# GpSimd instead of VectorE computes the low halves of eight of a mixer's fifteen weight slots

### What is the reference?

```python
for l in range(2):
    x = x + 0.5 * swiglu(rms_norm(x, ffn1_norm[l]), ...)
    h = rms_norm(x, mix_norm[l])
    pa, pb, pc, pd = jnp.split(h @ w_in[l], IN_SPLITS, axis=-1)   # 1024 x 2464
    ya = neighbourhood_mixer(pa, ...)   # group A
    yb = mla_mixer(pb, ...)             # B: two latents, an up-projection, rope
    yc = diff_mixer(pc, ...)            # C
    yd = gqa_mixer(pd, ...)             # D
    x = x + jnp.concatenate([ya, yb, yc, yd], axis=-1) @ w_out[l]
    x = x + 0.5 * swiglu(rms_norm(x, ffn2_norm[l]), ...)
    x = rms_norm(x, final_norm[l])
# second block: one layer with its own projections, two attentions, gates
```

### Which lines change?

GpSimd makes the low half of the slots of six projections (4, 5, 2, 9, 7, 8) and of two output slots (A and B), in both layers, with the same instruction. It does so at the place in `ORDER` where VectorE did, between its own roots and copies, which stay in order. A second semaphore counts its slots; those who wait for a low half wait for the one that fits. VectorE keeps the other slots.

```diff
+POOL_STEPS = [("proj", 4), ("proj", 5), ("proj", 2), ("proj", 9), ("proj", 7), ("proj", 8), ("wout", "A"), ("wout", "B")]
+POOL_SLOTS = sorted(SLOT_OF[step] for step in POOL_STEPS)
...
+        def wait_low(eng, r, l, i=None):
+
+            if r < 1 and l:
+                r, l = r + SLOTS, l - 1
+            if l < L and r in POOL_SLOTS:
+                eng.wait_ge(lo_pool, pool_no(r, l))
+            else:
+                n = RING + number_of(r, l) - (pool_no(r, l) if l < L else pool_no(0, L))
+                eng.wait_ge(lo_set, n if i is None else i * (2 * RING) + n)
...
             def load(slot_view, src, r, l, i=None):
-                sp.wait_ge(lo_set, number_of(r, l, i))
+                wait_low(sp, r - RING, l, i)
...
             def look_ahead(r, l, i=None):
 
-                rest_of_slot(r + 2, l, i)
+                if r + 2 not in POOL_SLOTS or l == L:
+                    rest_of_slot(r + 2, l, i)
...
+            def rest_of_slot(r, l):
+                w = slot_width(r)
+                pool.wait_ge(hi_set, number_of(r, l))
+                pool.tensor_tensor(w_lo[r % RING][:, 0:w], raw[r % RING][:, 0:w], w_hi[r % RING][:, 0:w].bitcast(F32),
+                                   ALU.subtract).then_inc(lo_pool, 1)
...
-                root_x(3 * l + 1)
-                for name in ROOTS:
+                for step in ORDER:
+                    kind, name = step
+                    if step in MIX_SLOTS and SLOT_OF[step] + 2 in POOL_SLOTS:
+                        rest_of_slot(SLOT_OF[step] + 2, l)
+                    if step == ORDER[0]:
+                        root_x(3 * l + 1)
+                    if kind != "norm":
+                        continue
                     if name == "B":
                         f = pj1[l][("proj", 4)]
```

More of the change, by code:

```diff
@@ L225, in build @@
         hi_set = sem("hi_set")
-        lo_set = sem("lo_set")
+        lo_set, lo_pool = sem("lo_set"), sem("lo_pool")
         slot_begun = sem("slot_begun")
@@ L317, in number_of, with pool_no @@
             return l * SLOTS + r if i is None else l * SLOTS + i * (2 * RING) + r
+        def pool_no(r, l):
+            return l * len(POOL_SLOTS) + sum(p <= r for p in POOL_SLOTS)
+        def wait_low(eng, r, l, i=None):
[6 more added lines that the diff above has]
+                eng.wait_ge(lo_set, n if i is None else i * (2 * RING) + n)
         def loads(r, l, i=None):
@@ L439, in slot @@
             def slot(r, l, i=None, chunks=DC, n=256):
-                pe.wait_ge(lo_set, number_of(r, l, i) + RING)
+                wait_low(pe, r, l, i)
                 return weights(r, chunks, n)
@@ L494, in weights_ready @@
                     elif hv == 0 and k == 6 or hv and k == 0:
-                        pe.wait_ge(lo_set, number_of(r, l) + RING)
+                        wait_low(pe, r, l)
                 def pairs(g, k):
@@ L671, in _ @@
                         wait_tr_done(pe, tr_[("latent", 0)], 2)
-                        pe.wait_ge(lo_set, number_of(UP_AT, l) + RING)
+                        wait_low(pe, UP_AT, l)
                         up = [w[UP_AT % RING] for w in (w_hi, w_lo)]
```

### What does the profiler show before the change?

The page is one execution under the profiler, slowest core; times in us unless marked ns, Lnnn a source line. Parts: engine busy times, 40 slices in busy tenths (PEclk is TensorE's granted clock), DMA queues, the critical chain, the costliest instruction groups (busy, mean ns, idle before and its releaser), DMA issues.

```text
span 1334.9 us, 24675 instructions
## 1 busy us (share of the span) xinstructions
PE 1268.9 (95%) x10500; PEld 1243.0 (93%) x10500; DVE 867.8 (65%) x979; ACT 642.3 (48%) x850; POOL 80.4 (6%) x57
## 2 busy tenths in 40 slices
PE   6999999977999999999999996999999999899997
PEld 6999999967999999999999985899999999899896
DVE  5765677875666666876667786485666654547665
ACT  5433356844443334533336764453333554756542
POOL 1110011210000000000010320000000000000000
PEclk9999999975999999999999995899999999999999
DMA  8876665320466655566665530256665555325542
GB/s 283 231 213 209 199 201 178 102 89 1 158 200 198 197 192 189 168 203 200 195 213 148 175 115 13 69 185 199 197 197 194 189 166 187 98 65 159 171 147 108
DMA packets 169513, 220.33 MB, mean 165 GB/s; under 512 B 5280, under 2 KB 152480, under 8 KB 169312
## 3 DMA queue, kind: packets, MB, share of 16 engines
q1 hardware_dynamic: 165680, 213.66, 50.0%
q0 software_dynamic: 2080, 2.48, 1.0%
q10 hardware_dynamic: 1680, 3.13, 0.7%
HBM read 218.15 MB, written 3.42 MB: 166 GB/s over the span
## 4 chain that ended last, share of the span: by engine, by line
PE 81%; DVE 10%; ACT 5%; issue 2%; DMA 1%; SPq 0%; POOLq 0%; POOL 0%; DVEq 0%; ACTq 0%
PE pj L433 11%; PE pj L436 11%; PE pj L437 11%; PE acc L436 8%; PE acc L433 8%; PE acc L437 8%; PE tr L433 5%; PE tr L436 5%; PE tr L437 5%; PE acc L616 4%; ACT probs L994 2%; DVE w_lo L1186 2%; ACT w_hi L875 1%; PE tr L608 1%; PE acc L596 1%
## 5 line engine op out<-in xcount | busy, mean ns | idle before, releaser
L1186 DVE TENSOR_TENSOR w_lo<-raw,w_hi 128x2048 fp32r<-128x2048 f32 (+2 forms) x206 | 459.3, 2230 | 236.8 <-ACT w_hi L875 235.6
L875 ACT ACTIVATE w_hi<-raw 128x2048 fp32r<-128x2048 f32 (+2 forms) x206 | 381.1, 1854 | 395.1 <-PE pj L433 140.5
L433 PE MATMUL pj<-hT_hi,w_hi 128*128 128x256 f32 x992 | 277.2, 279 | 5.5 <-DVE scratch L1559 3.1
L436 PE MATMUL pj<-hT_lo,w_hi 128*128 128x256 f32 x992 | 275.6, 278 | 0.0
L437 PE MATMUL pj<-hT_hi,w_lo 128*128 128x256 f32 x992 | 275.6, 278 | 0.0
L437 PE MATMUL acc<-act_hi,w_lo 128*128 128x256 f32 x704 | 194.3, 276 | 0.0
L436 PE MATMUL acc<-act_lo,w_hi 128*128 128x256 f32 x704 | 194.3, 276 | 0.0
L433 PE MATMUL acc<-act_hi,w_hi 128*128 128x256 f32 x704 | 194.3, 276 | 0.0
L433 PEld LDWEIGHTS pj<-hT_hi,w_hi 128*128 128x128 f32 x992 | 187.3, 189 | 6.9 <-DVE scratch L1559 3.5
L436 PEld LDWEIGHTS pj<-hT_lo,w_hi 128*128 128x128 f32 x992 | 187.4, 189 | 0.0
L437 PEld LDWEIGHTS pj<-hT_hi,w_lo 128*128 128x128 f32 x992 | 187.1, 189 | 0.0
(11 more groups left out here) (213 smaller groups left out, 2016.3 us busy)
## 6 DMA issues: line engine op xcount, KB each, us to landing
raw<-in_w_in SPq DMA_DIRECT2D x47, 1024.0 KB, 5.3
raw<-in_ffn_w_up SPq DMA_DIRECT2D x44, 1024.0 KB, 5.3
raw<-in_ffn_w_down SPq DMA_DIRECT2D x44, 1024.0 KB, 5.0
raw<-in_ffn_w_gate SPq DMA_DIRECT2D x43, 1024.0 KB, 5.4
raw<-in_w_out SPq DMA_DIRECT2D x12, 1024.0 KB, 5.0
raw<-in_w_proj_a SPq DMA_DIRECT2D x4, 512.0 KB, 3.5
raw<-in_w_proj_b SPq DMA_DIRECT2D x4, 512.0 KB, 4.0
raw<-in_w_proj_c SPq DMA_DIRECT2D x4, 512.0 KB, 3.4
```

What stands on the lines that cost most here:

```text
L433: ins = pe.matmul(out, lhs[0], rhs[0], start=first, stop=False, **kw)
L436: pe.matmul(out, lhs[0], rhs[1], start=False, stop=False, **kw)
L875: act.activation(w_hi[r % RING][:, 0:w], raw[r % RING][:, 0:w], ACT.Copy).then_inc(hi_set, 1)
L1186: dve.tensor_tensor(w_lo[r % RING][:, 0:w], raw[r % RING][:, 0:w], w_hi[r % RING][:, 0:w].bitcast(F32), ALU.subtract).then_inc(lo_set, 1)
```

### How fast was the old version?

| | |
|---|---|
| time, median of 3 (lowest to highest) | 1333.03 us (1330.23 to 1341.21) |
| profiled execution: its time, span | 1337.2 us, 1334.9 us |
| TensorE matmul busy | 1268.9 us (95%) |
| VectorE busy | 867.8 us (65%) |
| ScalarE busy | 642.3 us (48%) |
| GpSimd busy | 80.4 us (6%) |
| all `w_lo` subtractions on VectorE | 459.3 us in 206, mean 2230 ns |
| chain that ended last | PE 81%, DVE 10%, ACT 5% |

### What was predicted before the run?

The prediction took TensorE to set the pace where the change acts. 7.5 + 1 - 1.3 = 7.2 us per layer, 14 us in two layers, plus 4 us for the clock, gave 1351 us, between 1338 and 1366 us.

### What happened to the run time?

Slower: a run takes 3.8% more time than it did.

The changed kernel takes 1384.12 us (1375.71 to 1391.31) against 1331.66 us, each the median of four executions: ratio 1.0376, 95% interval 1.0297 to 1.0455, so 52.5 us slower. The profiled execution has a span of 1389.5 us against 1334.9.

A forecast was written before the change was run, and what follows sets the result against it.

The forecast's parts named there:

- Direction, slower: Whole kernel: slower by over 1% had chance 0.64, within 1% 0.30, faster by over 1% 0.06.
- What VectorE gives up therefore mostly turns into idle time: From 240 to 268 us TensorE sets the pace, so the 2.29 us a slot VectorE gives up mostly becomes idle time.
- 1.3 were forecast: Direct gain once per layer: scores at 276.55 no longer wait 1.27 us for VectorE behind two slots.
- The copy of the rope key behind two slots makes the scores late: GpSimd's copy waits behind projections 9 and 7; ScalarE's squares, then TensorE's scores start late, the scores by 7.5 us.
- GpSimd's time for a slot: GpSimd's subtraction of 2048 elements was estimated at 4.7 us, from 3.51 us for 1536.
- Late slots behind it: Slots 44 and later also come late from GpSimd, costing 1 us per layer.
- 7.5 + 1 - 1.3: Loss per layer: late scores plus late slots less the direct gain, 7.2 us, in two layers 14 us.
- whole forecast loss of 18 us: Both layers: 14 us from late scores, late slots and direct gain, plus 4 us for a lower clock.
- A lower clock behind the new pause: Part of the projections behind TensorE's new pause runs at a lower clock level, 4 us for both layers.
- The copy of 256 columns that the prediction reads: GpSimd's copy of the rope key, started at 244.79 us, was to move to about 254.1 and end at 255.4.

### Why was the prediction wrong?

The main cause: while GpSimd subtracts a slot, an instruction of VectorE with two SBUF operands (or a scaling from SBUF to SBUF) that starts behind it does not run beside it but waits for its end. In the changed kernel's trace six such instructions or pairs are held, a scaling for example for 5.57 us in place of 1.22, in all for 23.8 us a mixer. Three stretches of a mixer tell what came of it; their marks are VectorE's first instructions on the attention scores of steps 0, 2 and 4. From the mixer's start to score 0 layer 0 took 40.1 us in place of 34.1, and from score 2 to score 4 32.6 in place of 26.0, so 5.9 and 6.7 us more. That VectorE's being held is the cause and not GpSimd's slowness was measured in the first of them, with VectorE making all slots itself: two subtractions of 2048 columns added to GpSimd, whose results nobody used, made it 38.0 us in both layers, while two roots of 28 columns that kept GpSimd busy for 4.79 us each in the same places left it at 34.2 us. These two made 3.9 of the 5.9 us; the third held instruction of that stretch, 2.6 us longer than before in the changed kernel, had no counterpart there. In the other only the trace shows it: VectorE worked from score 2 to the end of group B's rope without a gap, 25.8 us in place of 19.5, and TensorE then waited 3.40 us for it. With GpSimd's subtractions cut to 16 columns, and all else as in the changed kernel, the whole loss was gone (1330.49 us against 1333.23). The Trainium skill, page "SBUF — State Buffer", section "Who interferes with whom", says that a VectorE instruction with two SBUF inputs contends with a GpSimd instruction that reads SBUF, and that one with at most one SBUF input, outside two modes that use both ports, does not. The traces agree: scalings 1.22 to 5.57 us, a product with one operand in PSUM 0.42 us at the same time. A pair of scalings that read one SBUF tensor each was held too, 5.00 us in place of 0.74; the trace does not tell in which mode they ran. In one case the traces go another way: the 28-column root reads SBUF as well, and by the rule it would contend, but the scaling beside it took 1.26 us. So not the length of GpSimd's instruction alone decides what is held.

Point by point:

- Direction, slower: right. The size was not: 1351 us was forecast, with 1366 as the upper bound, and 1384.12 measured.
- "What VectorE gives up therefore mostly turns into idle time": right as to the relief. With GpSimd's subtractions cut to 16 columns the kernel took 1330.49 us, ratio 0.9983 (0.9954 to 1.0011), and of the three stretches only that from score 2 to score 4 shrank, by 1.9 us in layer 0; 1.3 were forecast. Its premise, that TensorE sets the pace, did not outlast the change there: VectorE worked without a gap from score 2 on, and TensorE waited 3.40 us for it.
- The copy of the rope key behind two slots makes the scores late, 7.5 us a mixer: right, in mechanism and nearly in size. The stretch from score 0 to score 2 grew from 25.1 to 33.4 us, and ScalarE's squares of group B began right behind the copy. With the copy moved ahead of the slots the stretch fell back to 25.1 us and the kernel to 1361.12 us. That move also freed one scaling on VectorE (1.32 us in place of 5.46), so it does not separate the two.
- GpSimd's time for a slot, estimated at 4.7 us from 3.51 us for 1536 columns: right, 4.76 in the mean.
- Late slots behind it, 1 us a mixer: not seen in the changed kernel, where no wait of TensorE in the mixers is for a low half of GpSimd's. With the copy moved ahead there is one, of 1.04 us in layer 0.
- The step that failed is the sum itself, "7.5 + 1 - 1.3": it has a term for what VectorE gives up and for GpSimd's lateness, and none for what GpSimd's work does to the instructions that stay on VectorE. That term is 12.6 us in layer 0 (5.9 + 6.7, net of the relief) and 12.3 in layer 1, 25 us for both, larger than the whole forecast loss of 18 us. With it the sum is 2 x (8.3 + 12.6) = 42 us. Some 11 us of the measured 52.5 remain. In the spans they lie in the first feed-forward of layer 1 (6.2 us) and in the mixers' later stretches, whose length went up and down with the granted clock in kernels without this change too: from score 4 to score 6 it was 17.6 us at a clock of 0.67 in the kernel before and 19.1 at 0.59 in that with the added roots, against 19.9 at 0.59 here. They are not attributed.
- A lower clock behind the new pause, 4 us for both layers: the clock did fall, to 0.96, 0.84 and 0.81 in the three stretches, where it was 1.00 before, but what that cost is not separated. From score 2 to score 4 it did not set the length: with the copy moved ahead the clock there was 0.90 and the stretch as long (32.64 us against 32.60); TensorE waited 5.10 us there for VectorE.

The trace of the kernel before already held the sign, from the other side: there VectorE's wide subtractions hold small instructions of GpSimd. Of two roots of 2 columns the first took 2.80 us, beside a subtraction of VectorE, and the second, with none beside it, 0.69:

```profile
273.91 2.29 DVE L1186 TENSOR_TENSOR w_lo<-raw,w_hi 128x2048 fp32r<-128x2048 f32 x1
273.95 2.80 POOL L1696 TENSOR_TENSOR stat<-stat,half 128x2 f32<-128x2 f32 x1 [20.26 <-DVE stat L1177]
306.90 0.69 POOL L1696 TENSOR_TENSOR stat<-stat,half 128x2 f32<-128x2 f32 x1 [26.63 <-DVE stat L1177]
```

The copy of 256 columns that the prediction reads was another case. It began at 244.79 and ended at 246.08, right behind a subtraction of VectorE that ran from 243.53 to 245.82; in the changed kernel it took 0.39 us in place of 1.29. A small instruction that takes several times as long beside a wide one on the other engine was the warning.

The expectation that the time comes back when GpSimd's subtractions are cut into pieces fell as well. The kernel with pieces took 1379.09 us: a held scaling took 1.68 us in place of 5.57, but eight pieces took GpSimd 8.55 us where one whole subtraction had taken 4.62, and TensorE waited 4.90 us for them.

### What carries over to other kernels?

Idle time of GpSimd is no free capacity while VectorE streams SBUF operands: before a wide elementwise instruction moves there, list the VectorE instructions that will run beside it, and charge each that reads two SBUF operands or scales SBUF to SBUF with up to the whole GpSimd instruction (here 2.6 to 4.4 us for one of 3.7 to 5.0). Operations of few columns, such as the 28-column roots, or places where VectorE works from PSUM or reduces, are what held nothing here. The small ones can be held themselves: a 2-column root took 2.80 us beside VectorE's subtraction. And in an in-order queue, put the small instruction that others wait for ahead of the long ones: here that was worth 8.3 us a mixer.

### What did the runs show that was not expected?

- Cutting the GpSimd instruction does not make the work beside VectorE cheaper: with pieces of 256 columns, the sixteen pieces of two slots took 15.44 us from 278.67 to 294.11, where two whole subtractions had taken 9.29.
- A pause of TensorE had a price behind its end. In the kernel with GpSimd's subtractions in pieces TensorE waited 4.90 us for a low half; then 4.90 us were granted 0.50 of the clock (1.2 GHz), with 24 matmuls, and then the full 2.4 GHz, with 27 in 2.90 us. Busy time by stretch of that kernel:

```profile
225.50:230.40 4.90, 4.90 (x24) 4.90 (x24) 1.12 (x2) 1.91 (x1) 3.08 (x5) 0.50 0.87 289
230.60:233.50 2.90, 2.90 (x27) 2.77 (x27) 0.00 (x0) 0.09 (x1) 2.80 (x5) 1.00 0.26 81
```

- A root costs GpSimd 5.42 us for 32 columns, more than 4.76 for a subtraction of 2048, and yet the 28-column one held no VectorE instruction.
